# Expert weights in paired blocks of 512 intermediate columns: 256 rows of 1024 columns for each gate and up piece

### What does this kernel compute?

```python
def moe_swiglu(h, w_router, we_gate, we_up, we_down):
    b, s, d = h.shape
    t = h.reshape(b * s, d)
    logits = (t @ w_router).astype(F32)
    top_val, top_idx = lax.top_k(logits, TOP_K)
    gates = jax.nn.softmax(top_val, axis=-1)
    combine = jnp.einsum('tk,tke->te', gates, jax.nn.one_hot(top_idx, N_EXPERTS, dtype=F32))
    y = jnp.zeros_like(t)
    for e in range(N_EXPERTS):
        y = y + combine[:, e:e + 1].astype(t.dtype) * swiglu(t, we_gate[e], we_up[e], we_down[e])
    return y.reshape(b, s, d)
```

### What does the change do?

Gate and up weights of two neighbouring blocks of 512 intermediate columns now come together, a piece being 256 rows of 1024 columns in place of 512 rows of 512; the seventh block, which has no partner, keeps its old pieces. The blocks of a pair share one round: 4 gate pieces, 4 up pieces, and then the 4 down pieces of the pair before. The gate sums lie in banks 0 and 1 and the up sums in banks 2 and 3, and the next tile's transposed rows in banks 1 and 3. Silus, products, transposes and evictions come two at a time, and behind the last silu the eviction of the next tile's rows stands ahead of the remaining splits.

```diff
--- before.py
+++ after.py
@@ -232,12 +232,19 @@
         c_out5 = rows_of(w["nsa_w_out_3"], 0, KD)
 
 
+
+        pairs_ = [(f, min(f + 2, CF)) for f in range(0, CF, 2)]
+        LAST = len(pairs_) - 1
+
+        def pieces(j):
+            return 2 * (pairs_[j][1] - pairs_[j][0])
+
         moe_order = []
-        for f in range(CF):
-            moe_order += [(what, f, i) for what in ("gate", "up") for i in range(2)]
-            if f:
-                moe_order += [("down", f - 1, i) for i in range(2)]
-        moe_order += [("down", CF - 1, i) for i in range(2)]
+        for j, (f0, f1) in enumerate(pairs_):
+            moe_order += [(what, j, i) for what in ("gate", "up") for i in range(pieces(j))]
+            if j:
+                moe_order += [("down", f, i) for f in range(*pairs_[j - 1]) for i in range(2)]
+        moe_order += [("down", f, i) for f in range(*pairs_[LAST]) for i in range(2)]
         moe_at = {key: c for c, key in enumerate(moe_order)}
         assert len(moe_order) == MOE_CHUNKS and MOE_CHUNKS % RING == 0 and MOE_CHUNKS % SPLIT == 0
 
@@ -1087,7 +1094,8 @@
         def expert_chunk(n):
 
 
-            return (2, D) if moe_order[(n - N0) % MOE_CHUNKS][0] == "down" else (4, 512)
+            what, j, _ = moe_order[(n - N0) % MOE_CHUNKS]
+            return (2, D) if what == "down" or pieces(j) == 4 else (4, 512)
 
         def select(dve, w):
 
@@ -1101,7 +1109,7 @@
             for j in range(2):
                 act.wait_ge(m_x, w * 2 + (j + 1))
                 for k in range(4):
-                    last = nc.scalar.activation(XTH[:, 4 * j + k, 0:128], bank[2 + j][:, k * 128:k * 128 + 128], ACT.Copy,
+                    last = nc.scalar.activation(XTH[:, 4 * j + k, 0:128], bank[1 + 2 * j][:, k * 128:k * 128 + 128], ACT.Copy,
                                                 scale=col("od_ffn", 4 * j + k))
                 last.then_inc(m_xh, 1)
 
@@ -1110,7 +1118,7 @@
                 dve.wait_ge(m_xh, w * 2 + (j + 1))
                 for k in range(4):
                     last = nc.vector.scalar_tensor_tensor(out=XTL[:, 4 * j + k, 0:128],
-                                                          in0=bank[2 + j][:, k * 128:k * 128 + 128],
+                                                          in0=bank[1 + 2 * j][:, k * 128:k * 128 + 128],
                                                           scalar=col("od_ffn", 4 * j + k),
                                                           in1=XTH[:, 4 * j + k, 0:128].bitcast(F32),
                                                           op0=ALU.mult, op1=ALU.subtract)
@@ -1122,7 +1130,7 @@
             pe.wait_ge(o_copied, 2)
             for k in range(8):
                 for tt in range(TT):
-                    last = nc.tensor.matmul(bank[2 + k // 4][:, (k % 4) * 128:(k % 4) * 128 + 128],
+                    last = nc.tensor.matmul(bank[1 + 2 * (k // 4)][:, (k % 4) * 128:(k % 4) * 128 + 128],
                                             O[:, tt, k * 128:k * 128 + 128], MSEL[:, tt, :], start=tt == 0, stop=tt == 1,
                                             skip_group_check=True)
                 if k % 4 == 3:
@@ -1131,7 +1139,7 @@
         def turn_rows(pe, w):
             pe.wait_ge(row_in, 16 * w)
             for k in range(8):
-                last = nc.tensor.transpose(bank[2 + k // 4][:, (k % 4) * 128:(k % 4) * 128 + 128],
+                last = nc.tensor.transpose(bank[1 + 2 * (k // 4)][:, (k % 4) * 128:(k % 4) * 128 + 128],
                                            MX[:, k * 128:k * 128 + 128], ident[:, :])
                 if k % 4 == 3:
                     last.then_inc(m_x, 1)
@@ -1186,8 +1194,10 @@
                         k0 = 4 * f + 2 * half_
                         src = down[e, k0 * 128:(k0 + 2) * 128, :].rearrange("e (k p) n -> p (e k) n", p=128)
                     else:
-                        src = (gate if what == "gate" else up)[e, 512 * half_:512 * half_ + 512, 512 * f:512 * f + 512]
-                        src = src.rearrange("e (k p) n -> p (e k) n", p=128)
+                        nk, width = expert_chunk(n)
+                        src = (gate if what == "gate" else up)[e, 128 * nk * half_:128 * nk * (half_ + 1),
+                                                               1024 * f:1024 * f + width]
+                        src = src.rearrange("e (k p) n -> p (k e) n", p=128)
                     sp.dma_start(slot_ap(n, *expert_chunk(n)), src).then_inc(landed[n % RING], 16)
                     if c == 8 and moe_tiles.get(sp.engine) is not None:
                         sp.wait_ge(m_ya, i + 1)
@@ -1493,19 +1503,22 @@
                     nc.scalar.activation(MHT[f % 2][0], bank[4 + f % 2][:, :], ACT.Copy).then_inc(m_Th, 1)
 
                 done = SPLIT
-                for f in range(CF):
-                    last_gate = moe_at["gate", f, 1]
+                for j, (f0, f1) in enumerate(pairs_):
+                    last_gate = moe_at["gate", j, pieces(j) - 1]
                     moe_hi(act, w, range(done, last_gate + SPLIT))
                     done = last_gate + SPLIT
                     act.wait_ge(consumed, w * MOE_CHUNKS + (N0 + last_gate + 1))
-                    nc.scalar.activation(MHID[:, f % 2, 0, :], bank[f % 2 * 2][:, :], ACT.Silu).then_inc(m_silu, 1)
-                    if f >= 1:
-                        hidden_hi(f - 1)
+                    if j:
+                        act.wait_ge(m_mul, w * CF + f0)
+                    for f in range(f0, f1):
+                        nc.scalar.activation(MHID[:, f % 2, 0, :], bank[f % 2][:, :], ACT.Silu).then_inc(m_silu, 1)
+                    if j:
+                        for f in range(*pairs_[j - 1]):
+                            hidden_hi(f)
+                gathered_hi(act, w + 1)
                 moe_hi(act, w, range(done, MOE_CHUNKS - 2))
-                gathered_hi(act, w + 1)
-                moe_hi(act, w, [MOE_CHUNKS - 2])
                 hidden_hi(CF - 1)
-                moe_hi(act, w, range(MOE_CHUNKS - 1, MOE_CHUNKS + 2))
+                moe_hi(act, w, range(MOE_CHUNKS - 2, MOE_CHUNKS + 2))
                 act.wait_ge(consumed, w * MOE_CHUNKS + (N0 + MOE_CHUNKS))
                 act.wait_ge(y_sent, 16 * w + 16)
                 nc.scalar.activation(MY[:, 0:512], bank[6][:, :], ACT.Copy).then_inc(m_ya, 1)
@@ -1888,29 +1901,30 @@
                                             ALU.subtract).then_inc(m_Tl, 1)
 
                 done = SPLIT + 2
-                for f in range(CF):
-                    if f >= 1:
-                        last_gate = moe_at["gate", f, 1]
-                        moe_lo(dve, w, range(done, last_gate + SPLIT))
-                        hidden_lo(f - 1)
-                        if f == 1:
-                            dve.wait_ge(m_ct, w + 1)
-                            nc.vector.tensor_copy(MCOMB, bank[5][:, 0:S]).then_inc(m_ctc, 1)
-                        done = last_gate + SPLIT
-                    last_up = moe_at["up", f, 1]
+                for j, (f0, f1) in enumerate(pairs_):
+                    last_gate = moe_at["gate", j, pieces(j) - 1]
+                    moe_lo(dve, w, range(done, last_gate + SPLIT))
+                    done = last_gate + SPLIT
+                    if j == 0:
+                        dve.wait_ge(m_ct, w + 1)
+                        nc.vector.tensor_copy(MCOMB, bank[5][:, 0:S]).then_inc(m_ctc, 1)
+                    else:
+                        for f in range(*pairs_[j - 1]):
+                            hidden_lo(f)
+                    last_up = moe_at["up", j, pieces(j) - 1]
                     moe_lo(dve, w, range(done, last_up + SPLIT))
                     done = last_up + SPLIT
-                    dve.wait_ge(m_silu, w * CF + (f + 1))
+                    dve.wait_ge(m_silu, w * CF + f1)
                     dve.wait_ge(consumed, w * MOE_CHUNKS + (N0 + last_up + 1))
-                    if f >= 2:
-                        dve.wait_ge(m_T, w * CF + (f - 1))
-                    nc.vector.tensor_tensor(MHID[:, f % 2, 1, :], bank[f % 2 * 2 + 1][:, :], MHID[:, f % 2, 0, :],
-                                            ALU.mult).then_inc(m_mul, 1)
+                    for f in range(f0, f1):
+                        if f >= 2:
+                            dve.wait_ge(m_T, w * CF + (f - 1))
+                        nc.vector.tensor_tensor(MHID[:, f % 2, 1, :], bank[2 + f % 2][:, :], MHID[:, f % 2, 0, :],
+                                                ALU.mult).then_inc(m_mul, 1)
+                gathered_lo(dve, w + 1)
                 moe_lo(dve, w, range(done, MOE_CHUNKS - 2))
-                gathered_lo(dve, w + 1)
-                moe_lo(dve, w, [MOE_CHUNKS - 2])
                 hidden_lo(CF - 1)
-                moe_lo(dve, w, range(MOE_CHUNKS - 1, MOE_CHUNKS + 2))
+                moe_lo(dve, w, range(MOE_CHUNKS - 2, MOE_CHUNKS + 2))
                 dve.wait_ge(consumed, w * MOE_CHUNKS + (N0 + MOE_CHUNKS))
```

(50 more changed lines are left out.)

### What does the profiler show before the change?

How to read it: one execution, slowest core, us unless ns; L and a number is a source line. 1 busy time by engine, 2 the same in 40 slices (tenths; PEclk the granted TensorE clock), 3 DMA queues, 4 the chain that set the end, 5 groups by cost and what they waited for, 6 DMA issues and landing times.

```text
span 2201.4 us, 26408 instructions
## 1 busy us (share of the span) xinstructions
PE 2034.7 (92%) x9748; PEld 1688.6 (77%) x9748; DVE 1554.5 (71%) x1719; ACT 1308.7 (59%) x1390; POOL 111.8 (5%) x101
## 2 busy tenths in 40 slices
PE   6998797799999989999999999999999999999687
PEld 4787686678887878787888878787877877787576
DVE  5644673555457678888988888888889854664565
ACT  5444267443444467777777777777776755444243
POOL 0000210000000031000000000000007001000000
PEclk9999899899999999999999999999999999999698
DMA  9753542445555159999999999999999957154100
GB/s 354 237 179 106 172 157 75 153 159 187 192 171 191 59 215 394 360 391 356 381 369 369 387 364 376 371 383 355 379 369 378 353 172 229 51 165 136 39 1 29
DMA packets 236505, 537.23 MB, mean 244 GB/s; under 512 B 12453, under 2 KB 23697, under 8 KB 236305
## 3 DMA queue, kind: packets, MB, share of 16 engines
q1 hardware_dynamic: 225536, 515.80, 65.4%
q10 hardware_dynamic: 9072, 14.14, 1.8%
q0 software_dynamic: 1824, 6.31, 0.8%
HBM read 523.10 MB, written 13.12 MB: 244 GB/s over the span
## 4 chain that ended last, share of the span: by engine, by line
PE 80%; DVE 9%; ACT 6%; issue 4%; DMA 2%; ACTq 0%; DVEq 0%; SPq 0%; POOLq 0%; POOL 0%
PE bank L394 23%; PE bank L396 23%; PE bank L395 23%; DVE WL L944 3%; PE bank L508 2%; ACT WH L940 2%; PE bank L520 1%; PE bank L300 1%; DMA ring<-in_w_ada 1%; PE bank L2291 1%; PE bank L534 1%; PE bank L532 1%; PE bank L530 1%; PE bank L361 1%; ACT XTH L1104 1%
## 5 line engine op out<-in xcount | busy, mean ns | idle before, releaser
L944 DVE TENSOR_TENSOR WL<-ring,WH 128x2048 fp32r<-128x2048 f32 (+1 forms) x487 | 1116.1, 2303 | 367.3 <-ACT WH L940 364.5
L940 ACT ACTIVATE WH<-ring 128x2048 fp32r<-128x2048 f32 (+1 forms) x487 | 928.1, 1910 | 429.0 <-PE bank L396 403.6
L394 PE MATMUL bank<-WH,XTH 128*128 128x512 f32 (+2 forms) x1936 | 761.5, 393 | 30.9 <-DVE XTL L321 7.9
L396 PE MATMUL bank<-WH,XTL 128*128 128x512 f32 (+2 forms) x1936 | 751.0, 388 | 0.0
L395 PE MATMUL bank<-WL,XTH 128*128 128x512 f32 (+2 forms) x1936 | 750.9, 388 | 0.0
L394 PEld LDWEIGHTS bank<-WH,XTH 128*128 128x128 f32 x1936 | 370.8, 192 | 111.7 <-issue 19.2
L396 PEld LDWEIGHTS bank<-WH,XTL 128*128 128x128 f32 x1936 | 369.8, 191 | 74.6
L395 PEld LDWEIGHTS bank<-WL,XTH 128*128 128x128 f32 x1936 | 370.9, 192 | 70.3
L394 PE MATMUL bank<-WH,HTH 128*128 128x512 f32 x588 | 234.3, 398 | 28.2 <-DVE WL L944 19.2
L396 PE MATMUL bank<-WH,HTL 128*128 128x512 f32 x588 | 230.8, 393 | 0.0
L395 PE MATMUL bank<-WL,HTH 128*128 128x512 f32 x588 | 230.7, 392 | 0.0
(11 more groups left out here) (392 smaller groups left out, 1473.5 us busy)
## 6 DMA issues: line engine op xcount, KB each, us to landing
ring<-in_od_we_gate SPq DMA_DIRECT2D x112, 1024.0 KB, 7.0
ring<-in_od_we_up SPq DMA_DIRECT2D x112, 1024.0 KB, 7.3
ring<-in_od_we_down SPq DMA_DIRECT2D x112, 1024.0 KB, 6.9
ring<-in_w_in SPq DMA_DIRECT2D x20, 1024.0 KB, 5.1
ring<-in_fox_w_in SPq DMA_DIRECT2D x16, 1024.0 KB, 5.3
ring<-in_nsa_w_in SPq DMA_DIRECT2D x14, 1024.0 KB, 5.0
ring<-in_w_ada SPq DMA_DIRECT2D x12, 1024.0 KB, 14.1
ring<-in_ev_w_in SPq DMA_DIRECT2D x12, 1024.0 KB, 5.3
```

The costliest lines, as they stand in the source:

```text
L394: nc.tensor.matmul(out, x[0], wt[0][:, k, :], start=start, stop=False, skip_group_check=check)
L396: return nc.tensor.matmul(out, x[1], wt[0][:, k, :], start=False, stop=stop, skip_group_check=check)
L940: nc.scalar.activation(wh, slot_ap(n, nk, width), ACT.Copy).then_inc(hi_made, 1)
L944: nc.vector.tensor_tensor(wl, slot_ap(n, nk, width), wh.bitcast(F32), ALU.subtract).then_inc(lo_made, 1)
```

### How fast was the old version?

| | |
|---|---|
| time, median of 3 runs | 2201.31 us (2200.31 to 2206.27) |
| time of the profiled execution | 2203.12 us |
| its span | 2201.4 us |
| TensorE (PE) busy | 2034.7 us, 92% |
| VectorE (DVE) busy | 1554.5 us, 71% |
| ScalarE (ACT) busy | 1308.7 us, 59% |
| expert weights | 3 x 112 transfers of 1024 KB, 6.9 to 7.3 us from issue to landing |
| TensorE waiting for WL, whole span | 26.4 us in 15 waits, the longest 6.7 us |
| TensorE waiting for the hidden block's lower half (HTL) | 5.5 us in 8 waits, one for each tile |

### Did it help?

Slower: a run takes 2.6% more time than it did.

The changed kernel takes 2260.16 us (median of 4 runs, 2258.41 to 2261.94) against 2202.25 us for the kernel before: slower, ratio 1.0262, 95% interval 1.025 to 1.0274, or 58 us. The profiled executions differ by as much, 2259.9 against 2201.4 us.

A forecast was written before the change was run, and what follows sets the result against it. TensorE was taken to set the pace in the expert stage. A 5.9 us stop plus a 1.4 us wait less 1.9 us saved gives 5.4 us per tile, 43 us in eight, so 2201 + 43 = 2244 us, range 2226 to 2272.

The forecast's parts named there:

- The stop: At the seam of two tiles, TensorE stands still for 5.9 us, as ScalarE has split no pieces ahead.
- Rows of 1024 columns bring nothing by themselves: In the expert stage, splits wait for TensorE and not for transfers, so longer weight rows alone save nothing.
- Silus and evictions two at a time cost nothing: Within a pair, they delay the next split by some 1 us, yet it still ends before needed, barely.
- A second wait of 1.4 us: After the seam, VectorE's other work between its second and third piece makes TensorE wait about 1.4 us more.
- The likeliest case: At the seams of eight tiles, a net loss of 5.4 us each, 43 us in all, giving 2244 us.
- The savings: In each tile, 0.7 us for the hidden block's lower half and 1.2 us in WL waits go: 1.9 us.
- the clock rival: Behind each seam, the clock dips, adding 3 us each, 25 us in all; no separate chance given.
- The way to the other side: At the seam, late splits fit into existing waits, saving 1.4 us for each tile: 2190 us; chance of faster 0.06.

### Why was the prediction right?

**The main cause.** In its list ScalarE evicts the next tile's gathered rows before it splits the two pieces that follow the last up piece. The eviction must wait until TensorE has finished the up pieces and transposed the rows; when it is over, TensorE has used up every piece that was split. It stands still for 6.0 us in each of eight tiles. With that one step put back behind the two splits, and all else of the change kept, the kernel took 2197.64 us instead of 2260.16 us. With that one step moved forward in the kernel before, and nothing else changed, it took 2261.29 us instead of 2202.28 us.

**The stop: right.** The prediction added up the durations at the seam of the kernel before (0.4 us of transposes, 2.2 us of evictions, 1.9 us for a split, 2.3 us for a subtraction, less 0.9 us of TensorE's own transposes) to 5.9 us; the trace shows 5.96 us.

**Rows of 1024 columns bring nothing by themselves: it agrees, but was not tested alone.** Packets fell from 225536 to 176384 on the main queue, and transfers of expert weights land 7.2 to 7.6 us after their issue (6.9 to 7.3 us before), no sooner. In the expert stage TensorE never waited for a transfer, and ScalarE did so for 2.8 us in all (2.0 us before), so there was next to nothing to gain. No run has the wide rows without the pairs, so how the 4.6 us that both save together are shared out stays open.

**Silus and evictions two at a time cost nothing: right.** With the two splits back in front, the tile takes 120.0 us, less than the 121.0 us of before, and all of TensorE's waits for WL in the stretch with the expert stage are 6.3 us (9.1 us before).

**A second wait of 1.4 us: right as a mechanism, but too large, and it did not show.** It was forecast for the third piece behind the stop, since VectorE makes its product of gate and up and the gathered rows' lower half first. In the changed kernel the products ahead of it run at the low clock and take 1.4 or 2.4 us longer, more than the wait. With the stop filled by 50 transposes that nobody reads, which keep the clock up, it appeared with 0.89 us.

**The clock: the term that was left out.** The likeliest case had no term for it; it stood as a rival of 3 us for each tile, 25 us in all, on top of 2244 us. The clock does fall at each seam: 12 or 7 products 0.43 us apart in place of 0.23 us, 2.4 or 1.4 us for a tile, 15 us in eight tiles, and so less than the rival said. Its net price is smaller still: with the stop filled and the clock kept at 1.00 the kernel took 2253.07 us, 7.1 us less, since the second wait then shows. TensorE's busy time rose by 19.8 us for an unchanged number of products, and with the two splits back in front it was 2033.2 us, against 2034.7 us before. Some 5 us of the rise are not in the slow products; about half of that is 0.3 us more busy time in every tile, which the pairs have without a stop too, and the rest lies outside these tiles and stays open. The Trainium skill, TensorE: Matmul & The Clock Gate, Part 1, says that "the default state is throttled, and activity releases the throttle", and gives 426.7 ns between starts of products of 512 columns at the low clock; the trace agrees, with 0.43 us.

**The savings: counted too high.** The forecast took off 1.9 us for each tile, 0.7 us for the hidden block's lower half and 1.2 us by estimate in waits for WL. The first was right: that wait is gone. The second was not, and could not be: before, a tile had only 0.7 us of waits for WL. Outside the stops these fell from 9.1 to 53.1 - 48.0 = 5.1 us in the whole stage, half a microsecond for a tile. With the two splits back in front TensorE is idle for 0.1 us of a tile (1.4 us before) but busy for 119.9 us (119.6 us before), so the tile became 1.0 us shorter (121.0 to 120.0 us), not 1.9.

**The sum.** Forecast: 5.9 + 1.4 - 1.9 = 5.4 us for each tile, 43 us, 2244 us. As measured: 6.0 us of stop, 1.9 of slow products on average, -1.0 saved, 6.9 us for each tile, 55 us of the 58. Of the other 3 us, some 1.5 are in the last distance between tiles (8.4 us longer than before, not 6.9), and some 1 us lies ahead of the first seam. The forecast came near in part by luck: the missing clock term (1.9 us for a tile) and the second wait that did not show (1.4 us) nearly cancel, and the savings counted too high account for most of what is left. The measured 2260 us lies between the sum of 2244 us and the 2269 us that the clock rival would have given. The way to the other side, that the late splits would fit into waits already there, had no ground: before, TensorE waited 0.7 us for the hidden block's lower half and 0.7 us for WL in a whole tile.

### What carries over to other kernels?

Each engine of this kernel works its list in order, so an instruction that waits for the consumer must not stand ahead of the work that feeds this consumer. When a loop's order is rewritten, count at each such wait how many pieces the consumer still has in hand; none left means a stop of the whole chain (here eviction, split and subtraction, 6 us). Look at the producer's idle time ahead of its first late instruction (5.12 us here) and at what it could have done meanwhile.

When a stop of the pacing engine is forecast, give the clock behind it a term, and check which later waits the slower stretch hides: filling the stop brought only 7.1 us, removing it brought 62.5 us.

### What did the runs show of the hardware?

A stop of 6.0 us, once in some 128 us of otherwise full work, was enough for TensorE to come back at the 1.2 GHz level at each of the eight seams; the waits of 0.7 us that the kernel before has twice in a tile (1.06 us between two starts) did not lower the clock (1.00 in 1100 to 1200 us). How many products ran slow was not fixed by the stop: in the changed kernel it was 12, 7, 12, 7, 12, 7, 13 and 7 at stops of the same length and place, with tiles 128.4 and 127.4 us apart accordingly, and in the kernel before with only the eviction moved it was 7 to 12 in no such order, at the same stops. The Trainium skill, TensorE: Matmul & The Clock Gate, Part 1, says of kernel starts that the number of slow products varies from run to run; here it varied within one run. 50 transposes of 128 x 128 in the stop (5.62 us) kept the clock at 1.00 in the windows around the seam, though nothing was read from them.
